# First attention: Q stored densely, two heads per 128 partitions, and score matmuls over 64 partitions

### What is the reference?

```python
FOX_HEADS, FOX_HEAD_DIM, SEQ, Q_BLOCK = 8, 64, 2048, 128

def fox_attention(q, k, v, log_f):
    F = jnp.cumsum(log_f.astype(jnp.float32), axis=-1)
    scale = dh ** -0.5
    for i in range(S // Q_BLOCK):
        q0, q1 = i * Q_BLOCK, (i + 1) * Q_BLOCK
        s = jnp.einsum('bhqd,bhkd->bhqk', q[:, :, q0:q1], k[:, :, :q1]) * scale
        s = s + F[:, :, q0:q1, None] - F[:, :, None, :q1]
        s = jnp.where(mask, s, -jnp.inf)
        p = jax.nn.softmax(s, axis=-1)
        outs.append(jnp.einsum('bhqk,bhkd->bhqd', p, v[:, :, :q1]))
```

### What does the change do?

Q is kept like K: QF (in the same memory that QZ used) has four chunks of two heads each, and one ScalarE instruction of 128 partitions writes what two of 64 partitions wrote before. The eight memsets that zeroed QZ are gone; those that set VA to one stay. The score matmul takes 64 partitions of both operands, 0 to 63 for even heads and 64 to 127 for odd ones. The mask and value matmuls still contract over 128 partitions. The semaphore counts follow.

```diff
-                QZ = AR
+                QF = AR
...
-                            pe.wait_ge(s_qz, 2 * (4 * blk + s // 2 + 1))
+                            pe.wait_ge(s_qz, 4 * blk + s // 2 + 1)
...
-                    pe.wait_ge(s_qz, 32)
+                    pe.wait_ge(s_qz, 16)
...
                             h, qb, j = items[idx]
+                            p0 = (h % 2) * 64
...
                             i = pe.matmul(PS[idx % 4][:, 0:nq],
-                                          QK[:, (h // 2) * 2048 + j * 128: (h // 2) * 2048 + (j + 1) * 128],
-                                          QZ[:, h * 2048 + q0: h * 2048 + q0 + nq], start=True, stop=(not diag))
+                                          QK[p0:p0 + 64, (h // 2) * 2048 + j * 128: (h // 2) * 2048 + (j + 1) * 128],
+                                          QF[p0:p0 + 64, (h // 2) * 2048 + q0: (h // 2) * 2048 + q0 + nq],
+                                          start=True, stop=(not diag))
...
-                    for hh in range(2):
-                        hq = 2 * ch + hh
-                        act.activation(QZ[hh * 64:(hh + 1) * 64, hq * 2048 + blk * 512: hq * 2048 + (blk + 1) * 512],
-                                       bank[hh * 64:(hh + 1) * 64, :], AF.Identity, scale=0.125).then_inc(s_qz, 1)
+                    act.activation(QF[:, ch * 2048 + blk * 512: ch * 2048 + (blk + 1) * 512], bank, AF.Identity,
+                                   scale=0.125).then_inc(s_qz, 1)
...
-                    act.wait_ge(s_zero, 16)
+                    act.wait_ge(s_zero, 8)
...
-                        if s < 8:
-                            dve.memset(QZ[:, s * 2048:(s + 1) * 2048].bitcast(F32), 0.0).then_inc(s_zero, 1)
-                        else:
+                        if s >= 8:
                             dve.memset(VA[:, (s - 8) * 2048:(s - 7) * 2048], 1.0).then_inc(s_zero, 1)
```

More of the change, by code:

```diff
@@ L177, in build_nc @@
                 s_w = [sem(f"dma_wq{i}") for i in range(8)]
-                s_zero = sem("dve_qz_va_init")
+                s_zero = sem("dve_va_init")
                 s_qps = sem("pe_q")
                 s_kps = sem("pe_k")
-                s_qz = sem("act_qz")
+                s_qz = sem("act_q")
                 s_k = sem("dve_k")
```

### What does the profiler show before the change?

The page is one execution under the profiler, slowest core; times in us unless marked ns, Lnnn a source line. Parts: engine busy times, 40 slices in busy tenths (PEclk is TensorE's granted clock), DMA queues, the critical chain, the costliest instruction groups (busy, mean ns, idle before and its releaser), DMA issues.

```text
span 1195.7 us, 17791 instructions; the slowest of 8 cores (1180.4 to 1195.7 us)
## 1 busy us (share of the span) xinstructions
PE 993.9 (83%) x5528; PEld 501.4 (42%) x5605; DVE 692.6 (58%) x823; ACT 596.4 (50%) x1136; POOL 277.4 (23%) x274
## 2 busy tenths in 40 slices
PE   1379938898989886669666876999999999999997
PEld 0134415555555432434332433444444444444443
DVE  2744524666666474458544996777777777622222
ACT  1234217998898743445444884444455444321111
POOL 2200010000000042533541221445443344300000
PEclk9699978989998898889887997999999999999999
DMA  9862065222321095001405761454452322133332
GB/s 177 156 144 71 1 95 83 36 45 37 44 38 19 1 21 129 1 10 27 71 1 161 214 189 45 78 86 76 71 79 36 41 39 36 53 106 106 106 113 81
DMA packets 40087, 87.47 MB, mean 73 GB/s; under 512 B 7744, under 2 KB 8000, under 8 KB 39744
## 3 DMA queue, kind: packets, MB, share of 16 engines
q0 software_dynamic: 21456, 41.59, 24.0%
q1 hardware_dynamic: 18544, 44.75, 12.2%
HBM read 111.12 MB, written 16.79 MB: 107 GB/s over the span
## 4 chain that ended last, share of the span: by engine, by line
PE 69%; DMA 10%; DVE 10%; issue 6%; ACT 3%; POOL 1%; DVEq 0%; ACTq 0%; POOLq 0%; SPq 0%
PE ps L1194 25%; PE ps L1270 13%; PE ps L350 9%; PE ps L335 6%; DMA sb_wa<-wada 4%; PE ps L276 4%; PE ps L708 3%; PE ps L284 2%; DVE sb_rdf L522 2%; DMA sb_FW<-wtv 2%; PE ps L1092 2%; DMA sb_gmb<-gmh 1%; DMA sb_FW<-wfm 1%; DMA sb_OT<-xT 1%; DVE sb_Ym L969 1%
## 5 line engine op out<-in xcount | busy, mean ns | idle before, releaser
L1194 PE MATMUL ps<-sb_BIGA,sb_AR 128*128 128x512 bf16 x1379 | 303.3, 380 | 1.7 <-issue 0.2
L1227 DVE SCALAR_TENSOR_TENSOR sb_AR<-ps,sb_smalls,sb_AR 128x1024 f32<-128x1024 f32 (+2 forms) x176 | 225.7, 1283 | 84.7 <-ACT sb_AR L1203 74.8
L412 ACT ACTIVATE sb_ptf<-ps,sb_BIASF 128x256 bf16<-128x256 f32 x576 | 209.4, 516 | 41.7 <-PE ps L335 32.5
L1194 PEld LDWEIGHTS ps<-sb_BIGA,sb_AR 128*128 128x128 bf16 x1408 | 138.1, 98 | 166.8 <-issue 1.6
L1203 ACT ACTIVATE sb_AR<-ps,sb_smalls 128x1024 f32<-128x1024 f32 x88 | 105.9, 1203 | 158.4 <-PE ps L1194 158.4
L350 PE MATMUL ps<-sb_ptf,sb_VA 128*128 128x256 bf16 x576 | 159.6, 281 | 20.6 <-DVE sb_OT L525 17.9
L335 PE MATMUL ps<-sb_AR,sb_QKf 128*128 128x256 bf16 x576 | 157.5, 281 | 1.5 <-DVE sb_VA L438 1.4
L1270 PE MATMUL ps<-sb_wd,sb_G 128*128 128x512 bf16 x690 | 151.4, 379 | 0.7
L522 DVE RECIPROCAL sb_rdf<-ps 64x256 f32<-64x256 f32 x64 | 112.3, 1755 | 62.0 <-PE ps L350 61.3
L1181 POOL TENSOR_TENSOR sb_G<-sb_AR 128x2048 bf16<-128x2048 f32 x22 | 99.7, 4530 | 70.6 <-DVE sb_AR L1227 70.6
L1270 PEld LDWEIGHTS ps<-sb_wd,sb_G 128*128 128x128 bf16 x704 | 68.9, 98 | 83.0
(11 more groups left out here) (153 smaller groups left out, 1100.1 us busy)
## 6 DMA issues: line engine op xcount, KB each, us to landing
sb_wa<-wada POOLq DMA_DIRECT2D x48, 256.0 KB, 4.2
sb_AR<-wup POOLq DMA_DIRECT2D x44, 256.0 KB, 4.2
sb_OT<-xT SPq DMA_DIRECT2D x4, 2048.0 KB, 17.4
sb_xtC<-x SPq DMA_DIRECT2D x16, 512.0 KB, 4.9
x1s<-sb_x1C SPq DMA_DIRECT2D x16, 512.0 KB, 5.7
sb_BIGA<-x1s SPq DMA_DIRECT2D x16, 512.0 KB, 4.2
out<-sb_BIGA SPq DMA_DIRECT2D x16, 512.0 KB, 2.8
sb_FW<-wfm POOLq DMA_DIRECT2D x24, 256.0 KB, 8.6
```

The source lines that it names most:

```text
L412: act.activation(PT[idx % 4][:, 0:nq], PS[idx % 4][:, 0:nq], AF.Exp, bias=BIASF[:, bcol:bcol + 1]).then_inc(s_exp, 1)
L1194: ii = pe.matmul(PS[4 * (w % 2) + blk], W[w % 4][:, kc * 128:(kc + 1) * 128], hblk(kc, blk), start=(kc == 0), stop=(kc == 7))
L1227: dve.scalar_tensor_tensor(ACC[w % 3][:, lo:hi], PSALL[:, o + lo - sh: o + hi - sh], smalls[:, C_FCW + ch * 3 + tap: C_FCW + ch * 3 + tap ...
```

### How long did it take before?

| what | value |
|---|---|
| time before, median of 3 (range) | 1201.68 us (1199.71 to 1203.45) |
| the profiled execution's own time | 1197.5 us |
| its span, first to last instruction of the slowest core | 1195.7 us |
| spans of the 8 cores | 1180.4 to 1195.7 us |
| TensorE, ScalarE, VectorE, GpSimd busy, whole span | 83%, 50%, 58%, 23% |
| 80 to 160 us (projections): TensorE, ScalarE, VectorE busy | 77.96, 30.88, 42.11 of 80 us |
| 186 to 412 us (attention): TensorE, ScalarE, VectorE busy | 204.84, 206.65, 139.66 of 226 us |
| granted TensorE clock, attention | 0.92 of full speed |

### What happened to the run time?

Change in run time: +13.2%.

The changed kernel took 1360.11 us (median of 4, 1359.26 to 1362.07) against 1201.86 us before: a ratio of 1.132, 95% interval 1.1299 to 1.1342, 158 us more. Nearly all of it lies in attention: on the slowest core of each profiled execution, from the end of the wait for modulation weights to the end of the last reciprocal it lasted from 184.6 to 413.2 us before, and from 181.7 to 569.3 us after, 228.6 and 387.6 us. The kernels with matmuls in twos, with the free stream and with the 190 added matmuls ran once each.

A forecast was written before the change was run, and what follows sets the result against it. The prediction had ScalarE's exponentials pace attention at 0.36 us an item, with TensorE rising to 0.40 us after the change. 0.04 x 576 = 23 us more, less 1 us, on 1201.86 us gave 1223 us, range 1195 to 1306 us.

The forecast's parts named there:

- The direction: Whole kernel: slower by over 0.3% after the change, chance 0.50; within 0.3% had 0.33, faster 0.17.
- its own terms: Whole kernel: 23 us added in the first attention, less 1 us for lighter projections and missing memsets, giving 1223 us.
- the change of rows as the price: First attention: alternating 64-row and 128-row matmuls, twice per item, loses up to 0.14 us of overlap per change.
- 0.10 us of spare time per item: First attention: a 0.36 us item needs about 0.26 us of TensorE, leaving 0.10 us before TensorE sets the pace.
- two changes of 0.07 us each: First attention: half of the full overlap loss taken as an estimate, adding 0.14 us of TensorE per item.
- 0.26 + 0.14 = 0.40 us: First attention: TensorE work plus row changes per item, 0.04 us above the present pace, 23 us over 576 items.
- The credit of 1 us: Projections before attention: eight memsets gone and 32 evictions merged to 16, mostly hidden by waits, saving 1 us.

### Why was the prediction wrong?

The direction, given a chance of 0.50, was right and so was the place, but the time, 1223 us (its own terms add up to 1224) with a range up to 1306, was far too low: 1360.11 us.

**The main cause.** With score matmuls over 64 partitions between matmuls over 128, an attention item takes 0.65 us of TensorE instead of the 0.36 us at which ScalarE's exponentials paced it before. Two prices make this. Each change of the row count delays the next matmul by 0.10 us at full clock and 0.11 us at half, twice per item. And TensorE's clock stays at 1.2 GHz for all of attention (granted clock 0.50, before 0.92), which makes 256 columns take 0.21 instead of 0.11 us. From start to start of a score and a value matmul it is 0.325 us: 0.215 for the columns at half clock, as a kernel with all attention matmuls over 64 partitions shows it, and 0.11 for the change. Twice that is 0.65 us an item, and 387.6 us of attention instead of 228.6. With Q stored just as densely, but the scores over all 128 partitions, the kernel took 1199.46 us, as before: the loss comes with the row count and not with the new layout.

**What the prediction had right.** It said that the halved rows would save no time by themselves: in a stream of matmuls put behind attention, free of waits, 256 columns took 0.108 us over 64 rows and 0.109 over 128. The Trainium skill, "TensorE: Matmul & The Clock Gate", section "Why this matters for your kernels", says that a single matmul over 32 rows takes the same time as one over 128; the traces show the same for 64. The prediction named the change of rows as the price, and 0.10 us of spare time per item. It took an item as 0.26 us of TensorE and two changes of 0.07 us each, 0.40 us in all. Where the clock was 1.0, at the start of attention in a kernel that had kept TensorE busy up to there, the item took 0.43 us. That the two are so close is in part luck: two matmuls took 0.22 us in the free stream and not 0.26, and a change costs 0.10 us, not 0.07. The Trainium skill, "TensorEngine Tiling (Array Packing)", section "Key Properties", states that changing the tiling mode drains the engine. If a matmul over 64 rows counts as another mode (the profile writes it 64*128), the trace agrees in kind: weight loads that ran in the middle of the preceding matmul, 0.10 us after its start, now start 0.32 us after it, as that matmul ends. By this term alone the loss would have been (0.43 - 0.36) x 576 = 40 us, an estimate, some 1242 us and inside the range.

**The step that failed** is "0.26 + 0.14 = 0.40 us". Its terms were read where the clock was 1.0 (310 to 313.5 us of the kernel before), and the sum has no term for the clock: it is taken to stay so, without a reason. The kernel before showed that this is not given: it too begins attention at 0.5, after a 22 us wait, and got to 1.0 only between 190 and 192 us, after 128-row matmuls at 0.21 us from start to start. In the changed kernel it stayed at 0.50. Three runs show what this has to do with the rows. With all of attention's matmuls over 64 rows and no change of rows left, the same spacing did not raise the clock at all, and the kernel took 1241.76 us, 43 us more than before. When 190 matmuls over 128 rows were put into the wait, the changed kernel began at clock 1.0 and was back at 0.5 by 192 us (1354.36 us). With two score matmuls and then two value matmuls in turn, so with half the changes, and the same 190 matmuls ahead, the clock lasted for the first head on six of eight cores, was lost at the waits of the next, and was not regained (1304.57 us). The 128-row kernel loses it at such waits and regains it.

The two prices together are more than their sum, because ScalarE's 0.36 us hides the first part of either. Two matmuls need 0.22 us; the slow clock adds 0.21, and so do the changes. Either alone makes an item 0.43 us, 0.07 over ScalarE's pace; both make it 0.65, 0.29 over. In the kernel's time the slow clock without changes gave 43 us, the changes without the slow clock are an estimated 40 us, and both gave 158 us.

The Trainium skill, "TensorE: Matmul & The Clock Gate", section "What's actually happening", has the clock follow how busy TensorE has been. The traces agree with this only in part: in the changed kernel TensorE was busy 368.68 of 374 us and stayed at half, so busy time as the profile counts it does not tell the clock.

**The credit of 1 us** that the prediction gave to the lighter projections and the missing memsets cannot be seen: with dense Q and 128-row scores the kernel took 1199.46 us against 1198.88, a ratio of 1.0022 (1.0003 to 1.004). Attention began 2.9 us earlier on the slowest core after than on the slowest before (181.7 against 184.6 us), but from core to core of the kernel before that start varies from 168.3 to 184.6 us.

**What stays open.** In the changed kernel halved rows and gaps act at once, and which of them holds the clock down there is not separated. In a free stream begun at 1.0, 64 rows without gaps kept the clock for 40 us, and alternating lost it. All-64-row attention begun at 1.0 wasn't tried, nor 128-row matmuls with such gaps.

### What carries over to other kernels?

Zero padding that keeps every matmul at 128 rows can be worth its memory. Here halved rows saved no TensorE time, each change of the row count cost some 0.1 us, and because small items were paced by another engine, this ate the spare time first. Before summing TensorE times, look at the granted clock of the stretch and at how it gets there after a wait; a change that halves the rows of the matmuls or sets them further apart may keep it from rising, and the sum has to be made at both levels. If a head dimension of 64 must stay unpadded, group the matmuls of one row count: two score matmuls and then two value matmuls in turn, in place of one and one, saved 47 of the 158 us.

### What did the runs show of the hardware?

- A change between 64 and 128 rows, in either direction, costs about 0.10 us at clock 1.0 and 0.11 us at 0.5 (256 columns each), so it hardly follows TensorE's clock.
- TensorE can be busy almost without a pause for hundreds of microseconds at granted clock 0.5: 368.68 of 374 us in the changed kernel.
- Matmuls of 256 columns over 64 rows, with no change of rows between them, kept a clock of 1.0 (0.108 us each over 40 us, in a free stream that began at 1.0), and did not raise one of 0.5 (0.21 us each through all of attention, which began at 0.5). At the same 0.21 us, matmuls over 128 rows did raise it. That the clock at the start decides between the two is likely but not shown: the stream ran without the waits and the modulation's matmuls of attention.
